# A decode row's fourth chunk in fourteen down tiles: from TensorE's strips to ScalarE and GpSimd

### What does this kernel compute?

```python
h = h + (mixed @ lp['w_out']).astype(h.dtype)
u = jax.nn.relu(rms_norm(h, lp['norm_ffn']) @ lp['w_up'])
return h + ((u * u) @ lp['w_down']).astype(h.dtype)
```

### What does the change do?

In the down tiles of chunks 0 to 6 (fourteen of the sixteen) the first sub-block of the decode row is no longer multiplied by TensorE. ScalarE multiplies it by the row's values into a buffer of 128 x 512 (for chunk 0 into the accumulator itself), and GpSimd adds the buffers of chunks 1 to 6 into two accumulators, twelve additions in all. At the end TensorE sums these two accumulators with eight narrow products. VectorE's folds of the other three sub-blocks stay. Some semaphores are merged (`cleared2` into `cleared`, `kr_squared` into `kr_ready`) to make room for the two new ones.

```diff
+        self.on_pool = [int(g >= FIRST["mlp"] and MLP[(g - FIRST["mlp"]) // 2][0] == "down" and MLP[(g - FIRST["mlp"]) // 2][1] < NCH - 1) for g in range(len(STREAM))]
+        self.on_pe = [0 if pool else n for n, pool in zip(self.on_pe, self.on_pool)]
...
     def folds(self, g):
-        return sum(4 - n for n in self.on_pe[self.SPLIT:g + 1])
+        return sum(4 - n - m for n, m in zip(self.on_pe[self.SPLIT:g + 1], self.on_pool[self.SPLIT:g + 1]))
...
     def fetch(self, sp, g):
...
+            if self.on_pool[before]:
+                sp.wait_ge(self.scaled, sum(self.on_pool[:before + 1]))
...
+    lat_t, acc_p = p("latent_t", [P, 2, MH, OWN]), [p(f"pool_fold{i}", [P, 512]) for i in range(2)]
+    scaled = [Plan(nc, z_at + 4 * 512 * i)(f"scaled{i}", [P, 512]) for i in range(2)]
...
     def tensor(pe):
...
-                if i < NCH - 1:
-                    pe.wait_ge(un_done, 2 * i + 2)
                 for n in range(2):
                     if i < NCH - 1:
-                        down_row(n)
                         down(n).then_inc(ring.used, 1)
...
+        pe.wait_ge(ring.pool_folded, 2 * (NCH - 2))
+        for n in range(2):
+            for c in range(4):
+                mm(bank(2 * n)[32 * c:32 * c + 32, 0:P], ones_p[:], acc_p[n][:, P * c:P * c + P], start=False, stop=False, skip_group_check=True)
         for n in range(2):
             add_folded(len(STREAM) - 2 + n, acc_b[n], bank(2 * n)[:, 0:P])
...
     def scalar(act):
...
+            if what == "down" and i < NCH - 1:
+                act.wait_ge(un_done, 2 * i + 2)
+                for n in range(2):
+                    ring.wait_loaded(act, g + n)
+                    wait(act, ring.pool_folded, 2 * (i - 2) + n + 1 if i > 1 else 0)
+                    copy((acc_p if i == 0 else scaled)[n][:], ring.whole(g + n)[:, 0, :], u_p[i % 2][:, 0, LAST:LAST + 1]).then_inc(ring.scaled, 1)
...
         def fold(g, acc, x, first, free=0):
-            w, k0 = ring.whole(g), ring.on_pe[g]
+            w, k0 = ring.whole(g), ring.on_pe[g] + ring.on_pool[g]
...
     def gpsimd(pool):
...
+        for i in range(1, NCH - 1):
+            for n in range(2):
+                pool.wait_ge(ring.scaled, 2 * i + n + 1)
+                wait(pool, ring.pool_folded, 2 * i + n - 3)
+                G_.tensor_tensor(acc_p[n][:], acc_p[n][:], scaled[n][:], ALU.add).then_inc(ring.pool_folded, 1)
```

More of the change, by code:

```diff
@@ L164, in __init__ @@
         self.loaded = [nc.alloc_semaphore(f"ring_loaded{s}") for s in range(len(self.raw))]
-        self.hi_done, self.lo_done, self.used, self.folded = (nc.alloc_semaphore("ring_" + x) for x in ("hi_done", "lo_done", "used", "folded"))
+        self.hi_done, self.lo_done, self.used, self.folded, self.pool_folded, self.scaled = (nc.alloc_semaphore("ring_" + x) for x in ("hi_done", "lo_done", "used", "folded", "pool_folded", "scaled"))
         seven, most = [4, 5, 6, 1, 2, 3, 0], [7, 8, 9, 10, 11, 12, 2, 3, 0, 4, 5, 6, 1]
@@ L360, in program @@
     kr_sq = Plan(nc, rq_at + 8 * 1024 + 3200 + 2048)("kr_square", [P, NT, RD])
-    lat_t = Plan(nc, k_at)("latent_t", [P, 2, MH, OWN])
+    p = Plan(nc, k_at)
+    lat_t, acc_p = p("latent_t", [P, 2, MH, OWN]), [p(f"pool_fold{i}", [P, 512]) for i in range(2)]
+    assert p.at <= k_end, (p.at, k_end)
+    scaled = [Plan(nc, z_at + 4 * 512 * i)(f"scaled{i}", [P, 512]) for i in range(2)]
     p = Plan(nc, y_at)
@@ L408, in program @@
         "acc_out", "part_hi", "h_sq", "dsum", "u_relu", "cleared", "x_lo", "mean", "r_more"))
-    qa_ready, c_ready, k_sin_done, k_rot, qat_lo_done, cleared2, summed, wq_lo_done, qd_done = (sem(x) for x in (
-        "qa_ready", "c_ready", "k_sin_done", "k_rot", "qat_lo_done", "cleared2", "summed", "wq_lo_done", "qd_done"))
+    qa_ready, c_ready, k_sin_done, k_rot, qat_lo_done, summed, wq_lo_done, qd_done = (sem(x) for x in (
+        "qa_ready", "c_ready", "k_sin_done", "k_rot", "qat_lo_done", "summed", "wq_lo_done", "qd_done"))
     q_scaled, kn_red, a_out, a_ready, y_lo_done, block_set, sn_ready, silu_done, ret_ready = (sem(x) for x in (
@@ L418, in program @@
         "mix_step", "mixed", "h_done", "h_y2", "u_done", "y_ready", "rows_set"))
-    pool_step, kr_ready, kr_squared, rq_ready, k_cos, q_roped, q_squared, ct_lo_done = (sem(x) for x in (
-        "pool_step", "kr_ready", "kr_squared", "rq_ready", "k_cos", "q_roped", "q_squared", "ct_lo_done"))
+    pool_step, kr_ready, rq_ready, k_cos, q_roped, q_squared, ct_lo_done = (sem(x) for x in (
+        "pool_step", "kr_ready", "rq_ready", "k_cos", "q_roped", "q_squared", "ct_lo_done"))
     krp_sq, mx_step, stored, const_in, tables_in, table_in, query_in, uv_in, sn_stored = (sem(x) for x in (
@@ L982, in tensor @@
             down = lambda n: strips(g + n, bank(6 + n)[:, 0:256], lambda k: u_t[i % 2][:, k % 2, k // 2, :], i == 0, i == NCH - 1)
-            down_row = lambda n: new_row(g + n, bank(2 * n)[:, 0:P], lambda k: u_p[i % 2][:, k, :], i == 0)
+            down_row = lambda n: new_row(g + n, bank(2 * n)[:, 0:P], lambda k: u_p[i % 2][:, k, :], True)
             if what == "up" and i == 0:
@@ L1308, in u_new @@
                 act.wait_ge(ring.folded, ring.folds(DOWN_END[i - 2] - 1))
+                act.wait_ge(ring.scaled, 2 * (i - 1))
             nc.scalar.activation(u_p[i % 2][:, :, LAST], un_relu[i % 2][:], ACT.Square).then_inc(un_done, 1)
@@ L1431, in vector @@
         L(10)
-        V.memset(q_decayed[:], 0.0).then_inc(cleared2, 1)
-        dve.wait_ge(kr_squared, 1)
+        V.memset(q_decayed[:], 0.0).then_inc(cleared, 1)
+        dve.wait_ge(kr_ready, 3)
         V.tensor_reduce(kr_ss[:], kr_sq[:], AX.X, ALU.add).then_inc(summed, 1)
@@ L1437, in vector @@
         dve.wait_ge(q_t_out, 1)
-        dve.wait_ge(cleared2, 1)
+        dve.wait_ge(cleared, 6)
         V.tensor_tensor(q_decayed[:, :, NEW], q_t[:, :, NEW], const("gamma"), ALU.mult).then_inc(qd_done, 1)
@@ L1609, in vector @@
         dve.wait_ge(sn_stored, 16)
-        V.memset(scores[:, NT - 1], NEG).then_inc(cleared2, 1)
+        V.memset(scores[:, NT - 1], NEG).then_inc(cleared, 1)
         dve.wait_ge(roots, 4)
-        dve.wait_ge(cleared2, 2)
+        dve.wait_ge(cleared, 7)
         def prompt_scores(t):
@@ L1792, in gpsimd @@
         pool.wait_ge(kr_ready, 2)
-        G_.tensor_tensor(kr_sq[:], kr_tok[:], kr_tok[:], ALU.mult).then_inc(kr_squared, 1)
+        G_.tensor_tensor(kr_sq[:], kr_tok[:], kr_tok[:], ALU.mult).then_inc(kr_ready, 1)
         def gather(g):
```

### Where does the old version spend its time?

How to read it: one execution, slowest core, us unless ns; L and a number is a source line. 1 busy time by engine, 2 the same in 40 slices (tenths; PEclk the granted TensorE clock), 3 DMA queues, 4 the chain that set the end, 5 groups by cost and what they waited for, 6 DMA issues and landing times.

```text
span 376.0 us, 7560 instructions; the slowest of 8 cores (369.7 to 376.0 us)
## 1 busy us (share of the span) xinstructions
PE 351.3 (93%) x3060; PEld 266.1 (71%) x3060; DVE 267.8 (71%) x480; ACT 138.4 (37%) x312; POOL 39.3 (10%) x54
## 2 busy tenths in 40 slices
PE   0899997899999799999999989999999999999995
PEld 0799994468889668888888788566766655555553
DVE  3750999977956574779788887757220799999966
ACT  2659369275156766434344332030110221111100
POOL 0001246423024140000000000000000000000000
PEclk9999999899999989999999998999899999999999
DMA  7999656239009999579643629269386999999901
GB/s 193 334 334 331 225 178 183 102 103 282 24 4 293 296 293 335 143 235 320 238 145 115 222 85 282 82 207 312 154 292 207 329 349 329 348 340 341 356 27 29
DMA packets 15347, 84.59 MB, mean 225 GB/s; under 512 B 3118, under 2 KB 3792, under 8 KB 7120
## 3 DMA queue, kind: packets, MB, share of 16 engines
q1 hardware_dynamic: 14160, 79.39, 64.5%
q0 software_dynamic: 1152, 4.72, 4.0%
HBM read 83.15 MB, written 0.95 MB: 224 GB/s over the span
## 4 chain that ended last, share of the span: by engine, by line
PE 69%; DVE 14%; DMA 8%; ACT 4%; issue 3%; SPq 1%; DVEq 0%; ACTq 0%
PE pair L504 24%; DMA x_tok<-in_x_tok 6%; PE pair L513 5%; PE pair L476 4%; PE pair L477 4%; PE pair L478 4%; PE pair L604 3%; PE pair L837 3%; PE pair L650 2%; PE pair L817 2%; DMA ring_raw<-in_w_rg 2%; DVE ring_lo L220 2%; DVE fold L1531 2%; PE pair L725 2%; ACT square_junk L1051 2%
## 5 line engine op out<-in xcount | busy, mean ns | idle before, releaser
L220 DVE TENSOR_TENSOR ring_lo<-ring_raw,ring_hi 128x2048 fp32r<-128x2048 f32 (+2 forms) x17 | 34.2, 2013 | 19.9 <-ACT ring_hi L215 19.9
L476 PE MATMUL pair<-wq_hi,page_t_hi 128*128 128x260 f32 x128 | 38.7, 302 | 0.0
L477 PE MATMUL pair<-wq_hi,page_t_lo 128*128 128x260 f32 x128 | 36.2, 283 | 0.0
L478 PE MATMUL pair<-wq_lo,page_t_hi 128*128 128x260 f32 x128 | 36.2, 283 | 0.0
L1245 ACT ACTIVATE k_squares<-pair 128x512 f32<-128x512 f32 x32 | 19.2, 599 | 44.0 <-PE pair L478 42.8
L215 ACT ACTIVATE ring_hi<-ring_raw 128x2048 fp32r<-128x2048 f32 (+2 forms) x17 | 28.6, 1683 | 14.9 <-PE pair L563 5.3
L1589 DVE TENSOR_REDUCE page_ssq<-k_squares 128x8 f32<-128x512 f32 x32 | 21.7, 681 | 9.4 <-ACT k_squares L1245 9.2
L1531 DVE SCALAR_TENSOR_TENSOR fold<-ring_raw,padded,fold 128x512 f32<-128x512 f32 x31 | 23.3, 751 | 5.3 <-ACT padded L1309 3.8
L476 PEld LDWEIGHTS pair<-wq_hi,page_t_hi 128*128 128x128 f32 x128 | 24.1, 188 | 3.4 <-issue 1.5
L477 PEld LDWEIGHTS pair<-wq_hi,page_t_lo 128*128 128x128 f32 x128 | 24.1, 189 | 0.1
L478 PEld LDWEIGHTS pair<-wq_lo,page_t_hi 128*128 128x128 f32 x128 | 24.1, 188 | 0.0
(11 more groups left out here) (393 smaller groups left out, 882.5 us busy)
## 6 DMA issues: line engine op xcount, KB each, us to landing
ring_raw<-in_w_up SPq DMA_DIRECT2D x6, 1024.0 KB, 10.9
ring_late<-in_w_down SPq DMA_DIRECT2D x5, 1024.0 KB, 17.8
ring_raw<-in_w_down SPq DMA_DIRECT2D x5, 1024.0 KB, 20.3
ring_raw<-in_w_rv SPq DMA_DIRECT2D x4, 1024.0 KB, 7.3
ring_raw<-in_w_rg SPq DMA_DIRECT2D x4, 1024.0 KB, 7.8
ring_raw<-in_w_gr SPq DMA_DIRECT2D x4, 1024.0 KB, 7.5
ring_late<-in_w_up SPq DMA_DIRECT2D x4, 1024.0 KB, 8.7
ring_mid<-in_w_gm SPq DMA_DIRECT2D x3, 1024.0 KB, 13.3
```

What stands on the lines that cost most here:

```text
L220: self.nc.vector.tensor_tensor(self.low_of(g)[:, 0:k * c], self.raw_of(g)[:, 0:k * c], self.high[g % self.HI][:, 0:k * c].bitcast(F32), AL ...
L476: mm(out, xh, wh, start=(n == 0), stop=False, skip_group_check=True)
L477: mm(out, xl, wh, start=False, stop=False, skip_group_check=True)
L478: last = mm(out, xh, wl, start=False, stop=(n == len(pairs_of) - 1), skip_group_check=True)
```

### How fast was the old version?

| what | value |
|---|---|
| time, median of 3 runs | 376.99 us (376.72 to 379.27) |
| profiled execution: its own time | 377.82 us |
| profiled execution: span of the core shown (the slowest) | 376.0 us |
| TensorE busy / VectorE / ScalarE / GpSimd, whole span | 93% / 71% / 37% / 10% |
| 310 to 360 us: TensorE busy | 50.0 of 50 us |
| 310 to 360 us: VectorE busy | 46.5 of 50 us |
| 310 to 360 us: ScalarE / GpSimd busy | 6.75 / 0 us |
| 310 to 355 us: DMA | 329 to 347 GB/s |
| 360 to 370 us: DMA | 3 GB/s or less |
| waits of the folds over 0.5 us, 284 to 376 us | one, 3.8 us |
| first fold of the MLP starts | 294.69 us |

### Faster or slower?

The edit cost 1.7% of the run time.

The changed kernel takes 384.7 us, the kernel before 378.1 us beside it: a ratio of 1.0168, with a 95% interval of 1.0118 to 1.0217. It is slower by 6.6 us. Slow runs, in which the cores of a die ran at a lower granted clock (403.4 us once after the change, 421.1 us once before it), are left out of the ratios.

The account below looks back on a forecast made before the run. VectorE, held up by GpSimd's additions, becomes the bound in the MLP: twelve at 1.1 us make 13.2 us, less 3.76 us of slack is 9.4 us; 377.0 + 9.4 gives about 386 us, between 379 and 390.

Parts of the forecast that it names:

- TensorE's gain is capped by VectorE's slack: In the MLP, 5.0 us leave TensorE's path, but VectorE can start the last chunk at most 3.76 us earlier: 373.2 us.
- A GpSimd addition and a fold take turns: In the MLP, one engine waits for the other's instruction; early VectorE product took 1.47 us beside GpSimd's, 0.71 us alone.
- The price of an addition: On VectorE's MLP folds: 0.76 to about 1.2 us per GpSimd addition, say 1.1; twelve make 13.2 us.
- TensorE's 5.0 us are lost in waits for folds: In the MLP, VectorE becomes the bound, so TensorE's gain of 5.0 us is lost in waits for folds.
- The transfers did not bind: In the MLP, transfers are done some ten microseconds before the end and do not bind.
- ScalarE had time for its products: In the MLP's down tiles, ScalarE has time for its fourteen products; no size given.

### Why was the prediction right on the direction and too high on the price?

The main cause of the measured 6.6 us: each of GpSimd's twelve additions holds up one of VectorE's folds (the instructions that multiply a sub-block of 128 x 512 by the decode row's values and add it to an accumulator), by 0.87 us on average. The 86 folds took 64.6 us before and 75.0 us after, 10.4 us more, while VectorE had only 3.76 us of slack, its one wait ahead of the last chunk's folds. With the additions cut from 512 to 8 columns and everything else of the change kept, the folds took 64.6 us again and the kernel 374.4 us, faster than the 378.0 us before.

- *TensorE's gain is capped by VectorE's slack.* Forecast: the narrow products that go take 5.0 us off TensorE, of which at most 3.76 us can show, since VectorE folds without a pause but for that one wait. Right: with the additions cut to 8 columns, or replaced by fills of 128 x 960 zeros, the time falls to 374.4 us, by 3.6 us.

- *A GpSimd addition and a fold take turns.* The forecast read this from two places early in the kernel before, where a VectorE product of 0.71 us took 1.47 us beside a GpSimd product. Right: beside the additions single folds take 1.56 and 1.66 us in place of 0.76 us. It was narrower than forecast, though: twelve fills of 128 x 960, 0.90 us each, did not lengthen one fold. Of the two kinds of work tried on GpSimd only the additions, which read SBUF, held folds up; that it is the reading and not the adding was not tested by itself. The Trainium skill, "SBUF — State Buffer", section "Who interferes with whom", states this rule: a VectorE instruction with two SBUF inputs contends with a GpSimd instruction that reads SBUF, not with one that only writes. The additions and the fills here agree with both halves of it.

- *The price of an addition: here the forecast failed.* It put 1.1 us on each, 13.2 us for twelve, and so 9.4 us on the time, 386 us. Measured were 0.87 us each, 10.4 us for twelve, and 6.6 us on the time. (386 us lies nearer to the measured 384.7 us than this step deserves, by luck: the forecast starts from 377.0 us, and the kernel before took 378.1 us beside the changed one.) The forecast had a lower bound of 0.76 us from the product that grew from 0.71 to 1.47 us, and went near the upper one of about 1.2 us, taken from a five-column product that took 1.30 us and ended with GpSimd's instruction. No fold lost that much: the twelve long ones lost 0.79 to 0.94 us. And a fold does not stand for all of the addition's recorded length: twelve additions are recorded with 1.54 us each and cost 0.87 us each. At 256 columns they are recorded with 1.09 us and cost 0.33 us, at 8 columns with 0.35 us and cost nothing that shows.

  Part of the recorded length is GpSimd's own wait for the fold that runs when the addition begins, 0.41 us on average. Counted from the end of that fold, the additions of 512 columns end after 1.12 to 1.17 us, eleven of the twelve of 256 columns after 0.59 us (the twelfth began between two folds), and those of 8 columns that had to wait after 0.06 us. The prices of 0.87 and 0.33 us are about 0.26 us less than these; why that last part costs VectorE nothing stays open.

- *From 256 to 512 columns the price grows by 2.1 ns a column.* It rises from 0.33 to 0.87 us, (0.87 - 0.33) / 256 = 2.1 ns. The Trainium skill, "GPSIMD Engine Reference", section "Elementwise — side-by-side cycle accounting", gives 2.6 cycles of a 1.2 GHz clock for an element of a two-input operation, 2.2 ns as an estimate; the slope between the two widths measured here agrees.

- *TensorE's 5.0 us are lost in waits for folds.* Right: TensorE's waits for folds in the MLP rose from 0.8 to 10.8 us, and with its narrow products put back in all fourteen tiles, beside the additions, the kernel took 384.9 us, the same as without them. The transfers did not bind (in the MLP no wait of TensorE or VectorE is for a transfer) and ScalarE had time for its products (0.71 us each), as forecast.

### What carries over to other kernels?

Before moving elementwise work to an idle GpSimd, look at what VectorE does at those moments: a chain of instructions with two SBUF inputs and no pauses paid here for GpSimd's additions, 0.87 us at 512 columns and 0.33 us at 256, while narrow additions of 8 columns and fills, which only write, went free. When the busiest engine is relieved, take the next engine's slack as the most that can be won (here 3.76 of 5.0 us), and charge the move against that. To price a GpSimd instruction beside VectorE, look at how much longer VectorE's own instructions become, not at GpSimd's recorded length, which can hold GpSimd's own wait.

### What did the runs show that was not expected?

- The price does not shrink in proportion: an addition of half the columns costs 0.33 us, 38% of 0.87 us. With additions of 256 columns, which leave half of the first sub-block's sum out, the kernel comes out even at 377.98 us: the 3.9 us that the folds grew use up VectorE's slack of 3.76 us.

- TensorE's granted clock falls around its longest wait. The windows of the changed kernel (columns: window, its length, busy us and instructions of TensorE's products and weight loads, VectorE, ScalarE, GpSimd, then the granted clock of TensorE, DMA share and GB/s):

```profile
357.00:361.00 4.00, 0.18 (x2) 0.00 (x0) 3.83 (x4) 0.38 (x1) 2.25 (x2) 1.00 0.06 20
...
362.00:364.00 2.00, 2.00 (x14) 1.24 (x12) 1.80 (x4) 0.28 (x1) 0.00 (x0) 0.50 0.00 0
364.00:366.00 2.00, 2.00 (x16) 1.17 (x16) 1.93 (x3) 0.00 (x0) 0.00 (x0) 0.80 0.00 0
366.00:368.00 2.00, 2.00 (x20) 1.23 (x18) 1.80 (x4) 0.58 (x3) 0.00 (x0) 1.00 0.00 0
```

After the wait of 4.25 us for a fold the granted clock is 0.50 (1.2 of 2.4 GHz), and a tile's strips take 3.30 us in place of 1.95 us. VectorE sets the end there, so it costs little: at the very end VectorE waits 0.4 us for the last sum where it waited 0.2 us before. The lower mean clock of the changed kernel (0.973 to 0.981 on all cores, 0.980 to 0.995 before) does not explain the waits: on each of the eight cores the granted clock first falls to 0.50 in the MLP only after that wait for a fold has begun.
